# Moving POOL's halo copies, one pair's scores and one projection tile within the attention stage of a streaming encoder step

## What was changed

Three edits, nothing computed differently:

1. POOL makes both halo copies of the first pair first, then waits for the x step's two bias loads (a semaphore of their own, `bias_x_loaded`) and makes table x, then waits for the other two and makes tables 0 and 1; then halo 3, table 2, halo 4, table 3. SP issues the loads as `bias_x`, `mask_x`, `band_mask`, `band_bias`.
2. PE's `head_scores(PAIRS[2])` stands ahead of `turn_probs(BX)`.
3. The LRU and FoX part of projection tile 6 (six matmuls) stands behind the last `head_values`, ahead of the wait for `att_used`; in the loop tile 6 has only its band part left.

```
-        bias_loaded, x_own_loaded = sem("bias_loaded"), sem("x_own_loaded")
+        bias_x_loaded, bias_loaded, x_own_loaded = sem("bias_x_loaded"), sem("bias_loaded"), sem("x_own_loaded")
...
             sp.wait_ge(out_done, NO)
+            sp.dma_start(bias_x[:, :], i["rel_x"]).then_inc(bias_x_loaded, 16)
+            sp.dma_start(mask_x[:, :], i["bmask_x"]).then_inc(bias_x_loaded, 16)
+            sp.dma_start(band_mask[:, :], i["bmask"]).then_inc(bias_loaded, 16)
             sp.dma_start(band_bias[:, :, :].rearrange("p h c -> p (h c)"), i["rel"]).then_inc(bias_loaded, 16)
-            sp.dma_start(band_mask[:, :], i["bmask"]).then_inc(bias_loaded, 16)
-            sp.dma_start(bias_x[:, :], i["rel_x"]).then_inc(bias_loaded, 16)
-            sp.dma_start(mask_x[:, :], i["bmask_x"]).then_inc(bias_loaded, 16)
             sp.dma_start(x_own[:, :, :].rearrange("p k c -> p (k c)"), i["x_own"]).then_inc(x_own_loaded, 16)
...
-            for s in range(1, BX):
+            for s in PAIRS[0]:
                 halo_columns(s)
-                if s == 1:
-                    pool.wait_ge(bias_loaded, 64)
-                    band_table("x")
-                band_table(STEPS[s][1])
+            pool.wait_ge(bias_x_loaded, 32)
+            band_table("x")
+            pool.wait_ge(bias_loaded, 32)
+            band_table(0)
+            band_table(1)
+            for s, h in zip(PAIRS[1], (2, 3)):
+                halo_columns(s)
+                band_table(h)
             for s in range(BX + 1, NSTEP):
                 halo_columns(s)
...
+            head_scores(PAIRS[2])
             turn_probs(BX)
-            head_scores(PAIRS[2])
             mix_out(2, BY_LRU)
             values_x(BX)
...
             head_values(PAIRS[3])
+            mix_out(6, BY_LRU + BY_FORGET)
             pe.wait_ge(att_used, 6)
...
-                mix_out(d, BY_BAND if d < 6 else BY_LRU + BY_FORGET + BY_BAND)
+                mix_out(d, BY_BAND if d < KD - 1 else BY_LRU + BY_FORGET + BY_BAND)
```

## The program it belongs to

```
s = einsum(q, k) * scale;  s = where(valid, s + bias, -1e30)
p = softmax(s);            o = einsum(p, v)
mix = concat([o_fox, o_lru, o_band]) @ w_out
x = x + rms_norm(mix)
```

## Where the time went without the edit

| what | value |
|---|---|
| median of 3 runs | 395.17 us (393.83 to 396.08) |
| the profiled execution's own time | 394.73 us |
| its span, slowest core (core 4) | 392.7 us |
| spans of the 8 cores | 386.6 to 392.7 us |
| PE busy on core 4 | 366.1 us (93%) |
| DVE, ACT, POOL busy | 204.0, 146.1, 14.4 us |
| the chain that ended last, PE's share | 86% |

### Its profile

One profiled execution on the slowest core, in us unless ns is written; L12 is line 12 of the kernel. 1 busy time (PEld: TensorE's weight loads), 2 busy tenths in 40 slices (PEclk: granted clock), 3 DMA queues, 4 the chain that ended last, 5 costly groups with the idle time before them and its releaser, 6 DMA issues.

```text
span 392.7 us, 6850 instructions; the slowest of 8 cores (386.6 to 392.7 us)
## 1 busy us (share of the span) xinstructions
PE 366.1 (93%) x2873; PEld 341.9 (87%) x2873; DVE 204.0 (52%) x501; ACT 146.1 (37%) x257; POOL 14.4 (4%) x22
## 2 busy tenths in 40 slices
PE   2999999999999999999758999999999999999991
PEld 2899998998998988698457899999999999999990
DVE  3799777292697293722645437843423423423335
ACT  3695434967914857241524542300000000000032
POOL 0000000000000000000071000000000000000002
PEclk9999999999999999899889999999999999999997
DMA  7992234003302404670999637778788888830001
GB/s 173 306 338 86 77 114 134 2 0 108 108 1 88 127 3 115 207 214 11 298 319 350 232 125 319 274 248 262 254 279 270 254 275 259 271 131 0 2 7 60
DMA packets 14790, 65.82 MB, mean 168 GB/s; under 512 B 1936, under 2 KB 3732, under 8 KB 9768
## 3 DMA queue, kind: packets, MB, share of 16 engines
q1 hardware_dynamic: 14760, 65.38, 51.9%
HBM read 63.88 MB, written 1.50 MB: 166 GB/s over the span
## 4 chain that ended last, share of the span: by engine, by line
PE 86%; ACT 3%; issue 3%; DVE 3%; DMA 3%; POOL 1%; SPq 1%; DVEq 0%; POOLq 0%
PE PS L1630 23%; PE PS L1278 16%; PE PS L1291 12%; PE PS L1638 12%; PE PS L1337 4%; PE PS L1544 4%; PE PS L1521 3%; DMA x_in<-in_x 3%; PE PS L1260 2%; PE PS L1441 2%; PE PS L1489 1%; PE PS L1403 1%; PE PS L1351 1%; PE PS L1459 1%; ACT sq L544 1%
## 5 line engine op out<-in xcount | busy, mean ns | idle before, releaser
L1630 PE MATMUL PS<-x_g,direct 128*128 128x144 f32 (+1 forms) x496 | 63.9, 286 | 0.0
L1630 PEld LDWEIGHTS PS<-x_g,direct 128*128 128x128 f32 x496 | 62.3, 189 | 0.1
L763 ACT ACTIVATE conv<-conv 128x146 f32<-128x146 f32 x24 | 7.8, 326 | 120.8 <-DVE conv L1223 120.8
L1638 PE MATMUL PS<-f,dn 128*128 128x144 f32 x384 | 50.7, 286 | 0.2 <-DVE f L1230 0.2
L1638 PEld LDWEIGHTS PS<-f,dn 128*128 128x128 f32 x384 | 48.5, 190 | 0.4 <-issue 0.4
L1217 DVE TENSOR_TENSOR gate_pad<-PS,inverse 128x130 f32<-128x130 f32 x23 | 6.7, 293 | 71.8 <-PE PS L1630 71.8
L1630 PE MATMUL PS<-x_g,raw 128*128 128x146 f32 (+1 forms) x256 | 32.9, 286 | 0.0
L1630 PEld LDWEIGHTS PS<-x_g,raw 128*128 128x128 f32 x256 | 32.2, 189 | 0.0
L630 ACT ACTIVATE gate_r<-PS,par 64x348 f32<-64x348 f32 x24 | 13.1, 547 | 31.0 <-PE PS L1260 30.9
L1278 PEld LDWEIGHTS PS<-h_lo,w_hi 128*128 128x128 f32 x128 | 20.9, 188 | 1.6 <-issue 1.6
L1278 PE MATMUL PS<-h_lo,w_hi 128*128 128x384 f32 (+1 forms) x128 | 22.3, 328 | 0.0
(11 more groups left out here) (216 smaller groups left out, 570.2 us busy)
## 6 DMA issues: line engine op xcount, KB each, us to landing
direct<-in_wup SPq DMA_DIRECT2D x16, 1024.0 KB, 6.9
dn<-in_wdn SPq DMA_DIRECT2D x24, 512.0 KB, 6.2
raw<-in_win SPq DMA_DIRECT2D x8, 1024.0 KB, 5.8
raw<-in_wup SPq DMA_DIRECT2D x8, 1024.0 KB, 6.7
raw<-in_wo SPq DMA_DIRECT2D x2, 1024.0 KB, 7.1
cum_all<-cum_dram SPq DMA_DIRECT2D x1, 2048.0 KB, 9.3
direct<-in_wo SPq DMA_DIRECT2D x2, 1024.0 KB, 14.8
x_in<-in_x SPq DMA_DIRECT2D x4, 384.0 KB, 8.2
```

The costliest lines, as they stand in the source:

```text
L763: act.activation(conv[j % 3][:, :], conv[j % 3][:, :], ACT.Gelu_apprx_tanh).then_inc(gelu_ready, 1)
L1630: last = pe.matmul(ps[:, side * N:N + side * NY], w[:, side, k, :], x1_g[:, k, cols], start=j > 0 and side == 0 and k == 0, stop=k == KD - ...
L1638: last = pe.matmul(down_of(d), dn[j % DOWN_RING][:, d * P:(d + 1) * P], f[j % 3][:, :], start=j == 0 and d % 3 == 0, stop=j == FT - 1, ski ...
```

## Forecast, written ahead of the run

PE, busy 93% of core 4's span, was taken as the bound, with core 3 becoming slowest: -2.9 - 1.1 + 0.85 = -3.15. Span 3.95 us shorter, 394.73 to 390.8, plus 0.44, stated as 391.0; range 388.6 to 393.2.

## Timing with the edit

New time over old: 0.9895, so faster.

The changed kernel takes **391.0 us** (median of 6 runs, 390.65 to 391.93); the kernel before, run beside it, 395.55 us (6 runs, 393.83 to 396.39). The ratio of the mean times is **0.9895**, with a 95% interval of 0.9868 to 0.9921: faster by 1.05%. The profiled execution is the one of 390.65 us, its span 388.7. Lines of the changed kernel are four higher than those of before (five higher behind the added projection call). The experiments ran on other chips, with the kernel before beside them each time; on two of these the cores of one die held a lower clock in nearly every run, so five of the runs have no ratio here and are read by their intervals alone.

The account below looks back on a forecast made before the run.

Parts of the forecast that it names:

- Halo copy and first values: First pair's values on core 4: no wait for the halo copy, start 4.84 us earlier, full clock saves another 1.51.
- Table x and `normalise(1)`: POOL and VectorE: table x at 188.5 holds `normalise(1)` until 190.7 instead of 189.7, so `turn_probs(1)` starts 1.0 us later.
- What is left of that 1.0 us at the end of the projection part: Delay of `turn_probs(1)` still felt where the projection part ends: 0.6 us taken, bounds 0 and 1.0.
- the clock falls again: Rival: new waits before `turn_probs(1)`, `turn_probs(3)` or `mean_of_sums` leave PE at 1.2 GHz once more; 1.51 us, 392.5; chance 0.18.
- The big loads' landing "as now", and `normalise(3)` held: Core 4: loads land at 196.6, table 0 holds `normalise(3)` until 198.7, `turn_probs(3)` starts at 198.8; -5.0 us.
- the wait behind table 1 on core 3: Core 3: `normalise(3)` comes in behind table 1 at 199.45 and ends at 200.1; -2.9 us.
- the working's other bound, 4.1: Core 3: if `normalise(3)` slips in between the tables, the values' end at about 198.9 decides; -4.1 us.
- Part 2: Third pair's scores ahead of the x step's turn fill a 0.71 us gap; -1.1 us, bounds 0.7 and 1.4.
- Part 3: Tile 6's early matmuls delay the sums, so PE waits 1.4 us at `mean_of_sums`; +0.85 us, bounds -0.42 and +1.15.
- The rival in which it gains: Tile 6's early matmuls: if PE doesn't wait for the first sums, -0.42 instead of +0.85, time 389.7; chance 0.14.
- `normalise(4)` was held: Rival: on the slowest core a table also holds `normalise(4)`; 2 us on top, 393.0; chance 0.10.
- The late bias: Rival: `band_bias` lands late, PE waits before the second pair's values; landing at 205 gives 397; chance 0.06.

Follow-up runs that it names:

- Part 1 back: Changed kernel with POOL's list, SP's loads and the semaphore as before; median 421.57 us beside 423.27 of the kernel before, no ratio.
- Table x later: Changed kernel with one more wait on POOL, table x only after the first pair's normalising; ratio 0.9852 to the kernel before.
- e8: Changed kernel with table x after the first pair's normalising, tile 6 undone, `mean_of_sums` behind tile 7's matmuls; ratio 0.9848 to the kernel before.
- e9: e8 with the LRU parts of tiles 0, 1 and 2 one place earlier in PE's list; ratio 0.9864 to the kernel before.
- e10: Changed kernel with only the LRU parts of tiles 0, 1 and 2 one place earlier in PE's list; ratio 0.9924 to the kernel before.
- part 3 back: Changed kernel with projection tile 6's early part put back in the loop; ratio 0.9869 to the kernel before.

## Looking back

### Why the prediction came out as it did

The median is the one forecast, but two steps of part 1 missed, in opposite directions, and the slowest core was another one. That it agrees to the tenth is luck, the more so as the prediction's last sum does not come out: 390.8 and 0.44 are 391.2, not 391.0.

**Halo copy and first values: right.** No halo copy as releaser, no gap, and 1.78 us on every core, as worked out from the earlier trace rows. Part 1 back shows the gap again.

**Table x and `normalise(1)`: right.** 187.84 and 1.73 us on core 4, the gap 2.45 us for a forecast of 2.5. The Trainium skill has a rule that fits in "SBUF — State Buffer", section "Who interferes with whom": VectorE instructions of some kinds and GpSimd's exclude each other for a whole instruction, and the order of issue decides. The rows agree with that at 1.73 us, as `normalise(1)` ends 0.56 us behind the one table that was under way (189.37); the 5.13 us behind five POOL instructions on one core is longer than one instruction's lock.

**What is left of that 1.0 us at the end of the projection part: missed in size.** The prediction took 0.6, at most 1.0, as the stretch behind ran partly at low clock already and would give some of the delay back. On core 4 it gave none: that part ended 11.97 us behind the first bias issue before, and 13.81 in the changed kernel, +1.84; over the eight cores it was -0.06 to +2.55, +1.4 in the mean. Table x later takes it back (11.88). This is the rival "the clock falls again" at one of its three places, the first turn, at 1.2 us (1.84 less 0.6) for a price of 1.51. At `mean_of_sums` nothing fell. At `turn_probs(3)` the changed kernel has no gap to test it; where the experiments have one of 1.02 to 1.48 us there, on 14 cores of e8, e9, e10 and the repeat of the changed kernel, the way to the second pair's values keeps its 4.79 us.

**The big loads' landing "as now", and `normalise(3)` held: missed.** The tables started 9.6 us behind the first issue instead of 13.0 on core 4, and `normalise(3)` came 1.85 us later than the earliest time that the working gave it (15.05 us behind the issue, 197.90, for 13.20), because the scores ahead of it were slower: the two no longer met. The 0.7 us of gap ahead of `turn_probs(3)` was not there on core 4, nor was the wait behind table 1 on core 3. Why the loads landed earlier stays open: over the eight cores the last of the four was in 11.6 us behind the first issue in the kernel before and 11.5 in part 1 back, 11.0 with the old order alone, 10.4 in the changed kernel; these spreads overlap, and no run separates the order from the rest of the traffic.

**Together** `turn_probs(3)` on core 4 came 4.38 us earlier relative to the loads' issue (20.24 to 15.86), for a forecast of 5.0; on core 3 4.12 us (19.11 to 14.99), for 2.9. That is the working's other bound, 4.1, but `normalise(3)` did not slip in between the tables there; they were over.

**Part 2: right, a little small.** 1.35 us for 1.1. ACT turned the x step back 3.56 us behind the start of the second pair's values before and 3.90 us behind it after (207.40 less 203.50), 0.34 later and not 0.6: the scores took 1.19 us of PE's time (205.43 to 206.62), not 1.33. The exponent followed at once (ACT, core 4, after):

```profile
207.40 0.33 ACT L615 ACTIVATE turned_x<-PS 128x192 f32<-128x192 f32 x1 [2.43 <-PE PS L1458]
...
207.85 0.83 ACT L605 ACTIVATE probs<-probs,stat 128x640 f32<-128x640 f32 x1
```

**Part 3: right in sign and mechanism.** +0.97 for +0.85, gap 1.20 for 1.4, ended by DVE's second sum. The rival in which it gains falls with part 3 back.

**Sum on core 4:** -4.38 - 1.35 + 0.97 = -4.76, and its loads were issued 0.75 us earlier (183.60 to 182.85), which no part of the change touches: -5.51, for a measured -5.4 of the span. Core 3 gained as much and did not become the slowest; cores 1 and 6 are, at 388.7, the figure that the prediction had for core 3 for another reason. They have A at 20.65 us like most, and were 1.1 to 1.5 us later than core 4 at the loads' issue (183.93 and 184.30).

**The other rivals.** `normalise(4)` was held on every core (1.94 to 2.07 us) and cost nothing, since PE had the band's x scores to do; held for 4.83 and 4.85 us, with the loads in the old order, it cost 2.1 and 2.2 us (6.93 and 7.04 us from `turn_probs(3)` to the second pair's values instead of 4.79). The late bias did not come by itself, but where it was made to come it stood where the rival put it, halo 4 5.25 us behind the landing for "6.0 at most", with a low clock behind it that the rival did not price. The Trainium skill's rule on short idle spells ("TensorE: Matmul & The Clock Gate", section "A second HAM failure mode: psum-queue depth-cycling"), which the prediction set against the rows, was borne out in part: behind 1.20 us at `mean_of_sums` the clock stayed at 1.00 on all cores, but in e10 it fell to 0.50 behind two gaps of 0.51 and 0.85 us in a row, on seven cores.

### What to carry to other kernels

A gap on the busiest engine is worth filling only if what then ends last comes no later: part 3 filled 0.42 us and brought the sums that tile 7 was queued behind 1.0 us later, and moving the waiting instruction behind the work it blocked gave 0.4 us over leaving both as they were. Put a copy that a later step needs ahead of a wait that it does not need, but see what the freed engine does with the time: POOL's table came early enough to stand in VectorE's way, and a wait that kept it back made A another 1.1 us shorter. Count a gap ahead of matmuls with the clock behind it, on every core: here 1.0 us more of gap cost 1.4 us in the mean of the cores, and filling it with work taken from a later place moved the low clock there.

### What the runs showed of the hardware beyond that

- A VectorE `normalise` of 0.75 us was held for 5.13, 4.83 and 4.85 us by runs of POOL instructions that followed each other without a pause, and elsewhere in the same execution came in between two of them (2.09 us). What decides between the two wasn't found.
- Behind one and the same gap of 1.25 to 1.30 us (e10) the granted clock stayed at 1.00 on four cores and fell to 0.50 on two; behind 0.28 us (e9) it still fell on one and on two of eight cores. PE's instructions ahead of the gap are the same on all cores of a kernel.
- The same length of gap went with either clock, by place. Behind 1.47 us ahead of the first turn the clock was low on seven of eight cores before and on all in e8; PE had run short groups with gaps of 0.66 and 0.53 us just before. Behind 1.48 us ahead of `turn_probs(3)` (core 5 of e10) it stayed at 1.00; PE had run from the first turn to the end of the first values without a gap. That what PE did ahead makes the difference is not shown.
